# Fetching expert rows by an indirect DMA instead of gather matmuls, with gates on slots and pairwise sums in PSUM

## The chip, the core and the metric

One core of one Trainium2 chip runs the whole kernel. The metric is device time in microseconds (us) of one execution, less is better. The kernel is a Bass program: five engines run their own instruction streams and meet at semaphores. TensorE multiplies, VectorE, ScalarE and GpSimd work on SBUF and PSUM tiles, SyncE issues most of the loads.

## The reference, cut to what matters

One inference step of two transformer-like layers over T = 384 tokens (128 context tokens, 256 latent ones), model width D = 1024. Each layer has a dense part (one wide projection, three mixers, an output projection) and a mixture of experts. The change concerns the second:

```python
def grouped_moe(h, router_w, router_b, w_g, w_u, w_d):
    s = jax.nn.sigmoid(jnp.dot(h, router_w))
    # 16 experts in 4 groups: pick one group, then the top 2 experts in it
    ...
    gates = jnp.einsum('tk,tke->te', w, jax.nn.one_hot(eidx, N_EXPERTS))
    for e in range(N_EXPERTS):
        a = jax.nn.silu(h @ w_g[e]) * (h @ w_u[e])
        y = y + gates[:, e:e + 1] * (a @ w_d[e])
```

Each token goes to two of 16 experts, so an expert has 48 tokens on average. An expert's weights are 1024x512 (gate), 1024x512 (up) and 512x1024 (down) in float32: 6.3 MB.

## The kernel before, in words

**Precision.** Each float32 operand is split in two: a high part rounded to fp32r (TensorE's faster format) and a low part, the rest. A product is three matmuls (high x high, high x low, low x high), written by `mm3` (L524, its matmuls stand at L527).

**Weights.** A weight pair is a chunk of 2x128 rows by 512 columns (512 KB). SyncE loads it to one of six places of `raw` (L497). ScalarE writes the high part to `wxh` (L1660), VectorE (L2178) or GpSimd (L1763) the low part to `wxl`; that the low part is made frees the place in `raw`. An expert has 12 pairs: q = 0 to 3 gate, 4 to 7 up, 8 to 11 down. `POOL_Q` (L59) names those whose low part is GpSimd's: 2, 3, 8, 9. TensorE spends six matmuls of 512 columns on a pair, with the expert's tokens as stationary operand.

**Tokens of an expert.** The router gives each token of each expert a slot (0 to 127) or none. VectorE writes `pick` (L2184), a 0/1 matrix of 384 tokens by 128 slots: `iota` compared with `slot`. TensorE gathers by multiplying h2 (the normalized x, tokens on partitions, high and low parts) with `pick` (L1039): 48 matmuls of 256 columns for two experts at once. ScalarE and VectorE split the result into `xeT` (L1667, L2192). `turn_pick` transposes `pick` (L536 is the line of all transposes) and ScalarE copies it to `pickT` (L1673), with which the expert's output is put back to its tokens: `combine` (L1057), 12 matmuls an expert into PSUM banks 6 and 7, and VectorE adds gate times the result to `y` (L2209), six times an expert. If an expert has over 128 tokens a second pass runs; in this run it doesn't.

**Order.** Each engine's order is written out by hand, in `expert(...)` of each of the five programs; `expert_loop` (L370) unrolls two experts at each end and loops over four at a time between. On TensorE an expert is: q = 0 to 7, with a combine of the expert before after each q from 2 on; transposes of `ae` (= silu(gate) x up, L2232 on VectorE); `eaT`, its split (ScalarE L1687, VectorE L2237); then q = 8 to 11. The gathers of the next two experts stand around the transposes of `ae`: 12 ahead of them and 12 behind in an even expert, 24 behind them in an odd one, then a `turn_pick`. The last two experts have no gathers. The output of `down` is split to `oe` (ScalarE L1700, VectorE L2197).
On VectorE an expert is: picks (even experts), low parts 4 to 7 (q = 4, 5, 6, 7) with the additions to `y` between, `ae`, the last addition, low part 10, `eaT`, low part 11, `xeT` (odd experts), low parts of q = 0, 1 of the next expert, `oe`. On ScalarE: high parts 4 to 8, silu, 9 to 12, `eaT`, `xeT` (odd), `pickT`, 13 to 15, `oe`.

**Ahead of the loop.** h2 is made feature-major for the dense matmuls (hTh, hTl), and `back` (L993) transposes both parts back in 12 rounds, each copied out by ScalarE (L1637). Between stand pieces of the next layer's conditioning.

Of the kernel before, what the change touches and what calls it, by code (L numbers as in the profile page):

```python
# [24 lines left out]
P = 128  # L25
# [33 lines left out]
POOL_Q = (2, 3, 8, 9)  # L59
# [83 lines left out]
def bank_of(u):  # L143
# [20 lines left out]
AUX_ROUNDS = R_BACK + 4 * NT  # L164


PER = dict(
# [14 lines left out]
    pick_ready=NE, X_acc=NE, PT_acc=NE, PT_done=NE, xe_hi=NE, xe_ready=NE, silu_done=NE,  # L182
    a_done=NE, eT_acc=NE, eT_hi=NE, eT_ready=NE, out_hi=NE, out_ready=NE,
    comb_acc=6 * NE, comb_done=6 * NE, x_ready=NT,
# [14 lines left out]
def build(nc, io):  # L199
# [82 lines left out]
    xeT = place("xeT", [P, 2, KD, 2 * P], F32R, r_ya + 8192)  # L282
    xeT1 = place("xeT1", [P, 2, KD, P], F32R, r_uv)
    eaT = place("eaT", [P, 2, 4, P], F32R, r_uv + 8192)
    h2 = place("h2", [P, 2, NT, D], F32R, r_qk)
    y = place("y", [P, NT, D], F32, r_vv)
    pick = place("pick", [P, NT, 2, 2 * P], F32R, r_f)
    pick1 = place("pick1", [P, NT, P], F32R, r_f)
    pickT = place("pickT", [P, 2, NT, P], F32R, r_kc + 4096)
    oe = place("oe", [P, 2, D], F32R, r_ya)  # L290
# [6 lines left out]
    iota = place("iota", [P, P], F32)  # L297
# [36 lines left out]

    w_mod = io["w_mod"].rearrange("l k n -> (l k) n")
# [34 lines left out]
    def expert_loop(eng, expert):  # L370

        expert(0, 0, 0, first=True)
        expert(1, 1, 0)
        with eng.Fori(0, (NE - 4) // 4) as i:
            expert(i * 4 + 2, 0, 1)
            expert(i * 4 + 3, 1, 1)
            expert(i * 4 + 4, 0, 0)
            expert(i * 4 + 5, 1, 0)
        expert(NE - 2, 0, 1, last_pair=True)
        expert(NE - 1, 1, 1, last_pair=True, last_one=True)  # L380
# [37 lines left out]
    def sync_program(sp):  # L418
# [40 lines left out]
        for l in range(DEPTH):  # L459
# [25 lines left out]
            def expert(e, odd, pair, first=False, last_pair=False, last_one=False):  # L485
                for j in range(CHUNKS_EXPERT):
                    place = expert_chunk(l, 0, j)[0]
                    if first and j < RAW:
# [32 lines left out]
    def tensor_program(pe):  # L521
# [95 lines left out]
        for l in range(DEPTH):  # L617
# [332 lines left out]
            def logits(k):  # L950

                pe.wait_ge(sem("hT_ready"), at("hT_ready", l, KD + k + 1))
                if k == 0:
                    pe.wait_ge(sem("rw_ready"), 1)
                pe.matmul(ps[0:2 * NE, 4, 0:T], rwhl[:, k, :], hTh[:, k, :], start=k == 0, stop=False)
# [37 lines left out]
            def back(i):  # L993

                half, t, src = i // 6, i % 6 // 2, (hTh, hTl)[i % 2]
# [28 lines left out]
            for i in range(6, 12):  # L1024
                back(i)
                if more:
                    if i == 7:
                        part(10, 1)
                elif i == 8:
                    block_gate(blocks, 11, 1)  # L1030

            def gather(pair, half, bank, steps=(0, 1, 2, 3)):

                for i in steps:
                    k = 4 * half + i
                    o = ps[:, bank + i // 2, (i % 2) * 2 * P:(i % 2 + 1) * 2 * P]
                    for s in range(2):
                        for t in range(NT):
                            last = pe.matmul(o, h2[:, s, t, k * P:(k + 1) * P], pick[:, t, pair, :],  # L1039
                                             start=s == 0 and t == 0, stop=s == 1 and t == NT - 1)  # L1040
                if steps[-1] == 3:
                    last.then_inc(sem("X_acc"), 1)

            def turn_pick(pair, odd):
                for t in range(NT):
                    last = transpose(ps[:, 6, t * P:(t + 1) * P], pick[:, t, pair, odd * P:(odd + 1) * P].bitcast(F32))
                last.then_inc(sem("PT_acc"), 1)

            def combine(e, odd, c, after_first=False):

                t, half = c // 2, c % 2
                if c >= 2:
# [1369 lines left out]
```

## Time and profile before

| | |
|---|---|
| Median of 3 runs | 1882.32 us (1879.96 to 1884.48) |
| The profiled execution | 1880.12 us, span 1878.3 us |
| TensorE busy | 1735.3 us, 92% of the span |
| VectorE, ScalarE, GpSimd busy | 1139.8, 947.4, 773.5 us |
| Mean granted TensorE clock | 0.971 of full speed |
| HBM read | 348.3 MB |

The span is the time from the first to the last instruction of the profiled execution. The granted clock is 1.00 at 2.4 GHz and 0.50 at 1.2 GHz. In rows of the chain or of a timeline the columns are: start (us from the span's start), duration (us), engine, what it did. "x6" are six instructions put together. In brackets stands the idle time ahead of an instruction and what ended it. Matmuls are pipelined, so one of 0.39 us starts 0.23 us after the one before it.

### The profile page before, as it was taken

Reading aid. Unit: us, or ns where it says so; the run is one execution under the profiler, and the core shown is the slowest. Engines: PE = TensorE matmul, PEld = TensorE weight load, DVE = VectorE, ACT = ScalarE, POOL = GpSimd, SP = SyncE. Lnnn points to the kernel's source line nnn. Section 1 sums busy time; section 2 is a strip of 40 time slices with the busy share of each in tenths; the row PEclk is TensorE's granted clock in tenths of the full one; section 3 lists DMA queues with packets and bytes.
Section 4 is the critical chain, followed back from the end, with each engine's and each line's share of the span. In section 5 each row is a group of like instructions: output and inputs, shape, how many; then the busy total and the mean of one; then the engine's idle time right before and its main releaser. Section 6 shows DMA issues by size and latency. Waiting matters only on the chain.

```text
span 1878.3 us, 23795 instructions
## 1 busy us (share of the span) xinstructions
PE 1735.3 (92%) x8427; PEld 1361.0 (72%) x8427; DVE 1139.8 (61%) x1449; ACT 947.4 (50%) x1333; POOL 773.5 (41%) x301
## 2 busy tenths in 40 slices
PE   6999999999999999999959999999998899999996
PEld 2777778767667777877737787777775778777774
DVE  2325456633447888888762463675344688888885
ACT  2434354443457666666544344534534666666662
POOL 1344543435215444444425454434440444444442
PEclk9999999999889999999979999999997999999997
DMA  9743333343468777777837343334433578777783
GB/s 333 246 146 115 109 118 96 94 168 113 168 206 277 259 255 258 262 253 259 274 127 250 97 135 113 100 91 132 140 107 107 198 253 266 256 254 253 255 269 112
DMA packets 187335, 353.22 MB, mean 188 GB/s; under 512 B 13414, under 2 KB 19048, under 8 KB 187244
## 3 DMA queue, kind: packets, MB, share of 16 engines
q1 hardware_dynamic: 169056, 319.09, 52.1%
q10 hardware_dynamic: 18188, 32.92, 5.0%
q8 instruction: 57, 0.93, 0.2%
q14 instruction: 34, 0.28, 0.0%
HBM read 348.30 MB, written 3.67 MB: 187 GB/s over the span
## 4 chain that ended last, share of the span: by engine, by line
PE 75%; DVE 14%; issue 5%; ACT 4%; DMA 1%; DVEq 1%; POOL 0%; SPq 0%; ACTq 0%
PE ps L527 54%; PE ps L1039 5%; PE ps L536 4%; PE ps L1057 3%; DVE wxl L2178 3%; PE ps L555 2%; DVE y L2209 2%; PE ps L850 1%; DVE pick L2184 1%; ACT oe L1700 1%; PE ps L566 1%; PE ps L878 1%; PE ps L574 1%; PE ps L784 1%; DVE uv L1972 1%
## 5 line engine op out<-in xcount | busy, mean ns | idle before, releaser
L1753 POOL TENSOR_TENSOR wl<-raw,wh 128x1024 fp32r<-128x1024 f32 x168 | 407.9, 2432 | 560.3 <-ACT wh L1200 560.1
L1763 POOL TENSOR_TENSOR wxl<-raw,wxh 128x1024 fp32r<-128x1024 f32 x128 | 365.1, 2869 | 511.8 <-ACT wxh L1660 511.4
L1660 ACT ACTIVATE wxh<-raw 128x1024 fp32r<-128x1024 f32 x384 | 390.9, 1057 | 130.4 <-DMA raw<-w_e_down 92.8
L2178 DVE TENSOR_TENSOR wxl<-raw,wxh 128x1024 fp32r<-128x1024 f32 x256 | 376.2, 1496 | 15.0 <-ACT wxh L1660 14.8
L527 PE MATMUL ps<-wxh,xeT 128*128 128x512 f32 x1024 | 347.8, 391 | 4.0 <-POOL wxl L1763 3.4
L527 PE MATMUL ps<-wh,hTh 128*128 128x512 f32 x720 | 296.1, 411 | 10.6 <-POOL wl L1753 6.3
L1200 ACT ACTIVATE wh<-raw 128x1024 fp32r<-128x1024 f32 x168 | 176.2, 1055 | 238.3 <-PE ps L527 238.1
L527 PE MATMUL ps<-wh,hTl 128*128 128x512 f32 x720 | 284.7, 395 | 0.0
L527 PE MATMUL ps<-wl,hTh 128*128 128x512 f32 x720 | 284.0, 395 | 0.0
L527 PEld LDWEIGHTS ps<-wxh,xeT 128*128 128x128 f32 x1024 | 192.5, 188 | 48.2 <-issue 5.0
L527 PE MATMUL ps<-wxl,xeT 128*128 128x512 f32 x512 | 199.7, 390 | 0.0
L527 PE MATMUL ps<-wxh,eaT 128*128 128x512 f32 x512 | 167.7, 399 | 8.3 <-DVE eaT L2237 8.3
L527 PEld LDWEIGHTS ps<-wh,hTh 128*128 128x128 f32 x720 | 137.8, 191 | 44.9 <-POOL wl L1753 7.1
L527 PEld LDWEIGHTS ps<-wh,hTl 128*128 128x128 f32 x720 | 137.0, 190 | 30.1
L527 PEld LDWEIGHTS ps<-wl,hTh 128*128 128x128 f32 x720 | 137.8, 191 | 28.2 <-issue 0.5
L1057 PE MATMUL ps<-oe,pickT 128*128 128x512 f32 x384 | 124.5, 409 | 35.6 <-DVE y L2209 30.6
L2209 DVE SCALAR_TENSOR_TENSOR y<-ps,gate,y 128x512 f32<-128x512 f32 x180 | 131.5, 743 | 18.5 <-PE ps L1057 17.3
L527 PEld LDWEIGHTS ps<-wxh,eaT 128*128 128x128 f32 x512 | 96.9, 189 | 29.5 <-DVE eaT L2237 9.7
L1057 PEld LDWEIGHTS ps<-oe,pickT 128*128 128x128 f32 x384 | 70.0, 192 | 64.1 <-DVE y L2209 46.9
L527 PEld LDWEIGHTS ps<-wxl,xeT 128*128 128x128 f32 x512 | 96.2, 188 | 20.3 <-issue 0.2
L1039 PE MATMUL ps<-pick,h 128*128 128x256 f32 x768 | 103.5, 289 | 2.0 <-DVE xeT L2192 2.0
L2197 DVE TENSOR_TENSOR oe<-ps,oe 128x1024 fp32r<-128x1024 f32 x32 | 39.2, 1225 | 102.6 <-ACT oe L1700 102.6
(231 smaller groups left out, 2350.9 us busy)
## 6 DMA issues: line engine op xcount, KB each, us to landing
raw<-w_e_gate SPq DMA_DIRECT2D x128, 512.0 KB, 5.3
raw<-w_e_up SPq DMA_DIRECT2D x128, 512.0 KB, 4.3
raw<-w_e_down SPq DMA_DIRECT2D x128, 512.0 KB, 5.0
raw<-w_in SPq DMA_DIRECT2D x120, 512.0 KB, 3.7
own<-w_mod ACTq DMA_DIRECT2D x27, 1024.0 KB, 8.4
raw<-w_mod SPq DMA_DIRECT2D x42, 512.0 KB, 4.6
raw<-w_br_b SPq DMA_DIRECT2D x16, 512.0 KB, 3.8
raw<-w_out SPq DMA_DIRECT2D x16, 512.0 KB, 3.7
```

What stands on the lines that cost most here:

```text
L527: ins = pe.matmul(out, act_hl[i], w_hl[j], start=start and n == 0, stop=stop and n == 2)
L536: return pe.transpose(out, in_, ident[0:n, 0:n])
L555: last = pe.matmul(ps[32 * j:32 * j + 32, bank, :], cs[:, 4 * half + j, :], w[:, j, :], start=half == 0, stop=half == 1 and not (n in GATE ...
L1039: last = pe.matmul(o, h2[:, s, t, k * P:(k + 1) * P], pick[:, t, pair, :], start=s == 0 and t == 0, stop=s == 1 and t == NT - 1)
L1057: last = pe.matmul(ps[:, 6 + c % 2, :], pickT[:, odd, t, :], oe[:, s, half * W:(half + 1) * W], start=s == 0, stop=s == 1)
L1200: act.activation(wh[:, p % RING, :, :], raw[:, c % RAW, :, :], ACT.Copy).then_inc(sem("hi_done"), 1)
L1660: act.activation(wxh[:, q % RING_MOE, :, :], raw[:, place, :, :], ACT.Copy).then_inc(sem("hi_done"), 1)
L1753: pool.tensor_tensor(wl[:, p % RING, :, :], raw[:, PAIR_CHUNK[p] % RAW, :, :], wh[:, p % RING, :, :].bitcast(F32), ALU.subtract).then_inc( ...
L1763: pool.tensor_tensor(wxl[:, q % RING_MOE, :, :], raw[:, expert_chunk(l, 0, q)[0], :, :], wxh[:, q % RING_MOE, :, :].bitcast(F32), ALU.subt ...
L2178: dve.tensor_tensor(wxl[:, q % RING_MOE, :, :], raw[:, expert_chunk(l, 0, q)[0], :, :], wxh[:, q % RING_MOE, :, :].bitcast(F32), ALU.subtr ...
L2197: dve.tensor_tensor(oe[:, 1, :].rearrange("p (b n) -> p b n", b=2), ps[:, 4:6, :], oe[:, 0, :].bitcast(F32).rearrange("p (b n) -> p b n", ...
L2209: dve.scalar_tensor_tensor(dst, ps[:, 6 + c % 2, :], gate[:, t, bass.ds(e, 1)], dst, ALU.mult, ALU.add).then_inc(sem("comb_done"), 1)
```

## The change

1. Rows by DMA: h2 is put to a DRAM tensor `h2_rows`, each row 1024 features and the token's 16 gates. GpSimd fetches the 128 rows of an expert to `xg` by an indirect DMA with the row numbers `slot_index`; slots without token point behind the end and are skipped. TensorE transposes the fetched rows (8 of 128x128), and they are split to `xeT`, for one expert at a time.
2. The row numbers come from `token_sums`: three matmuls of `pick` with the tokens' numbers (2 columns), which VectorE reads (`slot_rows`). `pickT` is now made by VectorE from them, without a transpose.
3. Gates: each slot's gate comes with its row (`own_gate`) and is applied where `down`'s output is split to `oe`. So two experts' outputs can be summed in PSUM, and VectorE adds to `y` six times for two experts.
4. `POOL_Q` is (3, 9); low parts 2 and 8 go to VectorE. The loops unroll four experts at each end; GpSimd's is unrolled whole.
5. h2 is turned back in 6 rounds: 8 matmuls against an identity sum high and low part in PSUM.

```diff
-POOL_Q = (2, 3, 8, 9)
+POOL_Q = (3, 9)
...
-AUX_ROUNDS = R_BACK + 4 * NT
+AUX_ROUNDS = R_BACK + 2 * NT
+ROW = D + NE
+NO_TOKEN = 2 * T
...
+    xg = place("xg", [P, 2, ROW], F32, r_qk + 12288)
...
+    h2_rows = nc.dram_tensor("h2_rows", (T, ROW), F32).ap()
...
@@ tensor_program, read-back of h2 @@
                 for k in range(4):
-                    last = transpose(out[:, k * P:(k + 1) * P], src[:, 4 * half + k, t * P:(t + 1) * P].bitcast(F32))
+                    for s, src in enumerate((hTh, hTl)):
+                        last = pe.matmul(out[:, k * P:(k + 1) * P], src[:, 4 * half + k, t * P:(t + 1) * P], ident_r[:, :],
+                                         start=s == 0, stop=s == 1)
...
@@ tensor_program, loop @@
+            def token_sums(e, k, out):
+                pe.wait_ge(sem("pick_ready"), at("pick_ready", l, 1) + e)
+                for t in range(NT):
+                    last = pe.matmul(out, pick[:, k % 2, t, :], tokens_r[:, t, :], start=t == 0, stop=t == NT - 1)
+                last.then_inc(sem("idx_acc"), 1)
+
+            def turn_rows(k, half, bank):
+                for i in range(4):
+                    last = transpose(ps[:, bank, i * P:(i + 1) * P], xg[:, k % 2, half * W + i * P:half * W + (i + 1) * P])
+                return last
...
+                    if q == (3 if first else 1) and not ends:
+                        token_sums(e + 2, k, ps[:, 0, 0:2])
+                    if q >= 2 and k % 2 == 0 and not start:
...
+                        combine(e * 3 + (q - 2 - 6), q - 2, (0, 1))
...
+                    if q == 6 and not last_one:
+                        if not ends:
+                            pe.wait_ge(sem("idx_ready"), at("idx_ready", l, 3) + e)
+                        rows_landed(e + 1, k + 1)
+                        turn_rows(k + 1, 0, 0)
+                        turn_rows(k + 1, 1, 1).then_inc(sem("X_acc"), 1)
...
                 pe.wait_ge(sem("a_done"), at("a_done", l, 1) + e)
...
                 last.then_inc(sem("eT_acc"), 1)
-                if not last_pair:
-                    if odd:
-                        gather(1 - pair, 1, 2)
-                    else:
-                        gather(1 - pair, 0, 0, steps=(2, 3))
...
                 pe.wait_ge(sem("eT_ready"), at("eT_ready", l, 1) + e)
...
@@ scalar_program, loop @@
+                expert_hi(e, 9)
+                if not last_one:
+                    act.wait_ge(sem("X_acc"), at("X_acc", l, 3) + e)
+                    act.activation(xeT[:, (k + 1) % 2, 0, :, :], ps[:, 0:2, :].rearrange("p b (k n) -> p (b k) n", n=P), ACT.Copy
+                                   ).then_inc(sem("xe_hi"), 1)
+                for q in range(10, 12 if last_one else 13):
                     expert_hi(e, q)
                 act.wait_ge(sem("eT_acc"), at("eT_acc", l, 1) + e)
...
+                act.wait_ge(sem("xe_ready"), at("xe_ready", l, 2) + e)
                 act.wait_ge(sem("pair_used"), used_at(l, e, PAIRS_EXPERT - 1))
...
+                act.activation(oes[k % 2][:, 0, :].rearrange("p (b n) -> p b n", b=2), ps[:, 4:6, :], ACT.Identity,
+                               scale=slot_gate[:, k:k + 1]).then_inc(sem("out_hi"), 1)
...
@@ gpsimd_program @@
+            def fetch_rows(e, k):
+                pool.wait_ge(sem("idx_ready"), at("idx_ready", l, 1) + e)
+                pool.indirect_dma_start(xg[:, k % 2, :], None, h2_rows[:, :],
+                                        bass.IndirectOffsetOnAxis(ap=slot_index[:, k % 4:k % 4 + 1], axis=0),
+                                        bounds_check=last_row, oob_is_err=False).then_inc(sem(f"gathered{k % 2}"), 16)
+
+            def expert(e, k):
                 for q in POOL_Q:
...
+                    if q == POOL_Q[0] and e < NE - 2:
+                        fetch_rows(e + 2, k + 2)
...
@@ vector_program, loop @@
+                if not ends:
+                    make_pick(e + 2, k)
                 expert_lo(e, 3)
                 expert_lo(e, 4)
+                if not ends:
+                    slot_rows(e + 2, k + 2, ps[:, 0, 0:1])
...
                 for c in range(5):
                     expert_lo(e, 5 + c)
+                    added(c)
...
                 dve.tensor_tensor(ae[:, :], ps[:, 3, :], sg[:, :], ALU.mult).then_inc(sem("a_done"), 1)
+                added(5)
+                if not last_one:
+                    dve.wait_ge(sem("xe_hi"), at("xe_hi", l, 3) + e)
+                    own_gate(e + 1, k + 1)
+                    dve.tensor_tensor(xeT[:, (k + 1) % 2, 1, :, :], ps[:, 0:2, :].rearrange("p b (k n) -> p (b k) n", n=P),
+                                      xeT[:, (k + 1) % 2, 0, :, :].bitcast(F32), ALU.subtract).then_inc(sem("xe_ready"), 1)
                 expert_lo(e, 10)
                 dve.wait_ge(sem("eT_hi"), at("eT_hi", l, 1) + e)
...
                 expert_lo(e, 11)
+                turned_pick(e, k)
                 if not last_one:
                     for q in range(12, 15):
                         expert_lo(e, q)
```

## Rows read from the trace of the kernel before

**Rows 1.** The page: part 1 (busy us, share, instructions), part 4 (chain).

```profile
PE 1735.3 (92%) x8427; PEld 1361.0 (72%) x8427; DVE 1139.8 (61%) x1449; ACT 947.4 (50%) x1333; POOL 773.5 (41%) x301
...
PE 75%; DVE 14%; issue 5%; ACT 4%; DMA 1%; DVEq 1%; POOL 0%; SPq 0%; ACTq 0%
```

**Rows 2.** Two pairs of experts: window, us, busy by engine, clock, DMA share, GB/s.

```profile
592.14:641.42 49.28, 46.31 (x233) 38.46 (x232) 40.72 (x43) 31.09 (x34) 22.28 (x8) 1.00 0.76 254
740.50:788.12 47.62, 46.02 (x232) 38.52 (x232) 39.07 (x43) 31.09 (x34) 23.89 (x8) 1.00 0.79 263
```

**Rows 3.** The chain inside one pair of experts: start, us, what.

```profile
641.42 2.88 PE ps L1039 x24
644.30 0.33 PE ps L536 x3
644.63 5.51 PE ps L527 x24
...
667.35 1.43 PE ps L1039 x12
668.78 0.44 PE ps L536 x4
...
680.54 0.45 PE ps L1057 x2
680.99 1.36 PE ps L527 x6
```

**Rows 4.** Timeline of VectorE in the same pair.

```profile
651.22 1.23 DVE L2197 TENSOR_TENSOR oe<-ps,oe 128x1024 fp32r<-128x1024 f32 x1 [2.33 <-ACT oe L1700]
652.36 2.22 DVE L2184 TENSOR_SCALAR pick<-iota,slot 128x128 fp32r<-128x128 f32 x6
654.50 2.35 DVE L2178 TENSOR_TENSOR wxl<-raw,wxh 128x1024 fp32r<-128x1024 f32 x2
...
657.43 3.32 DVE L2178 TENSOR_TENSOR wxl<-raw,wxh 128x1024 fp32r<-128x1024 f32 x1
...
667.00 0.69 DVE L2232 TENSOR_TENSOR ae<-ps,sg 128x512 f32<-128x512 f32 x1 [0.57 <-PE ps L527]
...
669.89 0.69 DVE L2237 TENSOR_TENSOR eaT<-ps,eaT 128x512 fp32r<-128x512 f32 x1 [0.40 <-ACT eaT L1687]
```

**Rows 5.** Timeline of ScalarE in the same pair.

```profile
644.34 1.03 ACT L1667 ACTIVATE xeT<-ps 128x1024 fp32r<-128x1024 f32 x1 [1.36 <-PE ps L1039]
...
645.63 2.96 ACT L1660 ACTIVATE wxh<-raw 128x1024 fp32r<-128x1024 f32 x3
```

**Rows 6.** Timeline of GpSimd in the same pair.

```profile
657.26 5.73 POOL L1763 TENSOR_TENSOR wxl<-raw,wxh 128x1024 fp32r<-128x1024 f32 x2 [3.75 <-ACT wxh L1660]
```

**Rows 7.** Waits of the same pair: us in total, times, longest.

```profile
PE ps L1057 <- DVE y L2209: 3.0, 2, 1.8
```

**Rows 8.** Last experts, ahead of `down` and `down`: us, TensorE, weight loads, clock.

```profile
931.89:934.85 2.96, 0.82 (x6) 1.00 0.86 289
934.85:940.60 5.75, 5.74 (x24) 1.00 0.67 209
1847.54:1850.50 2.96, 0.82 (x5) 1.00 0.00 0
1850.50:1857.86 7.36, 7.35 (x24) 0.77 0.00 0
```

**Rows 9.** Timeline between router and first expert, layer 0, all engines.

```profile
521.26 0.95 PE L566 MATMUL ps<-sel,modrow 128*128 128x2 f32 x8
...
536.27 0.15 DVE L2169 TENSOR_SCALAR flag<-cnt 128x1 int32<-128x1 f32 x1
...
536.47 1.27 DVE L2184 TENSOR_SCALAR pick<-iota,slot 128x128 fp32r<-128x128 f32 x6
...
552.08 0.50 PE L527 MATMUL ps<-wxh,xeT 128*128 128x512 f32 x1
```

**Rows 10.** DMA issues: count, KB each, median us to landing.

```profile
new_v<-vv ACTq DMA_DIRECT2D x2, 512.0 KB, 4.0
```

More of the change, by code:

```diff
@@ L163 @@
 R_BACK = R_LOGITS + 1
-AUX_ROUNDS = R_BACK + 4 * NT
+AUX_ROUNDS = R_BACK + 2 * NT
+ROW = D + NE
+NO_TOKEN = 2 * T
+COMBINED = 6 * (NE // 2 + 1)
 PER = dict(
@@ L370, in expert_loop, with is_expert @@
     def expert_loop(eng, expert):
[L372 to L380, printed above, removed]
+        for e in range(4):
+            expert(e, e)
+        with eng.Fori(0, (NE - 8) // 4) as i:
+            for k in range(4):
+                expert(i * 4 + (4 + k), k)
+        for e in range(NE - 4, NE):
+            expert(e, e % 4)
+    def is_expert(e, n):
+        return isinstance(e, int) and e == n
     landed = [sem(f"chunk_landed{i}") for i in range(RAW)]
@@ L1023, in tensor_program @@
             last.then_inc(sem("slot_acc"), 1)
[L1024 to L1036, printed above, removed]
-                    for s in range(2):
[L1038 to L1052, printed above, removed]
-                    pe.wait_ge(sem("comb_done"), at("comb_done", l, c - 1) + e * 6)
-                elif c == 1 and not after_first:
-                    pe.wait_ge(sem("comb_done"), at("comb_done", l, 0) + e * 6)
-                for s in range(2):
-                    last = pe.matmul(ps[:, 6 + c % 2, :], pickT[:, odd, t, :],
-                                     oe[:, s, half * W:(half + 1) * W], start=s == 0, stop=s == 1)
-                last.then_inc(sem("comb_acc"), 1)
@@ L1061, in expert @@
-            def expert(e, odd, pair, first=False, last_pair=False, last_one=False):
-                rows = slice(odd * P, (odd + 1) * P)
-                if not odd and not first:
+            if more:
+                part(10, 1)
+                block_gate(blocks, 10, 0)
+            else:
+                block_gate(blocks, 11, 1)
+            def token_sums(e, k, out):
[3 more added lines that the diff above has]
+                last.then_inc(sem("idx_acc"), 1)
@@ L1065, in expert @@
+            def expert(e, k):
+                first, last_one = is_expert(e, 0), is_expert(e, NE - 1)
+                ends = isinstance(e, int) and e >= NE - 2
+                start = isinstance(e, int) and e < 2
+                if not first:
                     pe.wait_ge(sem("xe_ready"), at("xe_ready", l, 2) + e)
@@ L2209, in combine @@
[L2209 to L2218 removed]
+                dve.wait_ge(sem("comb_acc"), at("comb_acc", l, 1) + count)
@@ new lines, in combine, with expert @@
+                if write:
+                    dve.tensor_copy(dst, ps[:, 6 + c % 2, :]).then_inc(sem("comb_done"), 1)
+                else:
+                    dve.tensor_tensor(dst, ps[:, 6 + c % 2, :], dst, ALU.add).then_inc(sem("comb_done"), 1)
+            def expert(e, k):
+                first, last_one = is_expert(e, 0), is_expert(e, NE - 1)
+                ends = isinstance(e, int) and e >= NE - 2
+                start = isinstance(e, int) and e < 2
+                if not ends:
+                    make_pick(e + 2, k)
```

263 lines of the change are left out of this document (131 added, 132 removed).

## The prediction

> **What bounds the kernel now.** I read the page first: TensorE is busy for 92% of the span and carries 75% of the chain that ended last, VectorE 14% [rows 1]. The time is TensorE's, so each wait that TensorE does not cover is time. The expert loops are the stage that the change touches, some 390 us of each layer, the first from 552 us on [rows 9]. The table by stage shows their beat: two experts take 49.3 us (seven pairs of each loop are alike; one in four is 1.7 us shorter), at full granted clock [rows 2].
>
> The chain inside a pair prices TensorE's work [rows 3]: six 512-column matmuls (one weight pair) 1.36 us, 24 of them 5.51; two combine matmuls 0.45; 24 gather matmuls 2.88, 12 of them 1.43; four transposes of `ae` 0.44; three of `pick` 0.33. A pair of experts is 144 weight matmuls 32.8, 24 combines 5.4, 48 gathers 5.75, transposes 0.88 + 0.66: 45.5 us. The other 3.8 us are waits. The waits of the pair name the largest: TensorE before a combine for VectorE's `y`, 3.0 us [rows 7]. Its cause is in VectorE's and GpSimd's timelines: a low part (`wxl`) takes 1.22 us, but 3.32 where it starts behind a GpSimd one of the same kind [rows 4, 6], and `y` queues behind it.
>
> **What goes from TensorE.** 48 gathers and 6 pick transposes a pair: 5.75 + 0.66 = 6.4 us. What comes: 16 transposes of fetched rows at 0.11 (from the four in 0.44) = 1.8, and 2x3 tiny matmuls of two columns. For these the nearest row is eight with 2 columns in 0.95 us at most [rows 9]: 0.12 each, 0.7. The combines stay: 24 a pair, only summed in PSUM, so that VectorE has 6 additions to `y` instead of 12. TensorE's work is 45.5 - 6.4 + 2.5 = 41.6 us. If waits stayed at 3.8, the pair would take 45.4 and the kernel lose some 58 us. They don't stay, since the gathers were also the cover of two handovers.
>
> **The cover that is gone.** Between the last `up` matmul (q = 7) and the first `down` matmul stands a chain: VectorE `ae` 0.69, four transposes 0.44, ScalarE `eaT` high 0.6, VectorE `eaT` low 0.69 [rows 4]. Now 24 gathers stand in it. In experts 14 and 15 no gather does, and all four of them (two stand in the rows) show the price: 2.96 us from the end of the matmuls to the first `down` matmul, of which TensorE fills 0.44 to 0.77 [rows 8]. After the change every expert is like this, and more is queued in it. VectorE has `ae`, (even experts) the last `y` 0.66, the gate copy 0.1 (the one-column `flag` takes 0.15, overlapped in part [rows 9]), `xeT` low 1.22 (the shape of `oe` low [rows 4]; it stood behind `eaT` before), `wxl` of q = 10 1.15, and only then `eaT`. ScalarE now waits with `xeT` high 1.02 [rows 5] for the row transposes that stand after q = 6, and has high parts 10, 11, 12 behind it (2.96 for three [rows 5]) before `eaT` high.
>
> I write down one expert of each kind from the first matmul. End of the old expert: ScalarE `oe` high to 1.2, VectorE `oe` low to 2.5, three picks to 3.15 (six take 1.27 undisturbed [rows 9]; 2.22 in [rows 4], where GpSimd's op stood in the way). TensorE has q = 0, 1 done at 2.73 and now waits there for the picks: a new wait of 0.47, then the token sums to 3.6.
> - Odd expert (no combine): q = 2 to 6 at 10.4, row transposes 11.3, q = 7 12.7. VectorE `ae` to 13.6, transposes to 14.07; ScalarE: `xeT` 11.5 to 12.5, three high parts to 15.45, `eaT` to 16.0; VectorE `xeT` to 14.8, q = 10 to 15.9, `eaT` to 16.73. `down` starts at 16.8, ends at 22.25.
> - Even expert: each of q = 2 to 7 has four combine matmuls (0.90) behind it: q = 6 and rows at 15.9, q = 7 and the last combine at 18.15. `ae` is ready by then; transposes to 18.64; VectorE: `y` 18.97, gate copy 19.1, `xeT` 20.25, q = 10 21.4, `eaT` 22.0. `down` to 27.54.
>
> Together 49.8 us, against 49.2 (a mean of the six pairs from 592 to 887 us): +0.6 a pair, +8 us over some 14 pairs. The gain of 3.9 us a pair has gone into new waits.
>
> **VectorE, GpSimd, DMA beside it.** GpSimd gives two of four low parts to VectorE: per pair 4x1.15 = +4.6, the transposed picks 2x0.4 (an estimate from 0.277 for a third of the columns), six `y` fewer -4.0, small writes 0.6: VectorE has about 40 us of 49.8, and the places where it is behind are those above. GpSimd's two left (q = 3, 9) fall in the middle of VectorE's low parts, where it has 1 to 2 us of slack in both kinds of expert; the wait for `y` of [rows 7] I therefore take as gone. The issue of the indirect DMA has no row here. Bounds: nothing, or as much as GpSimd can hide. It is free from about 1 us of an expert to 8, the second low part must be ready at 18 to 23, so up to 8 us are hidden; I take it at nothing. Rows are used an expert later than they are asked for. It costs 0 with this cover, and one for one beyond it. Bytes: 12.6 MB of weights a pair plus under 1.1 MB of rows in 49.8 us are some 270 GB/s, against 263 carried now by the shorter pair [rows 2]: hidden, with chunks asked for earlier than now.
>
> **The clock.** In the last expert of layer 1 the clock fell behind the 2.96 us: 24 `down` matmuls took 7.36 instead of 5.5 us, at a mean granted clock of 0.77, so partly at the lower of the two levels (1.2 GHz). In the last expert of layer 0 the same stretch left it at 1.00, and 24 took 5.75 [rows 8]; so it did in expert 14 of both layers. So one in four fell at 2.96 us, and a fall costs 1.85. The new stretches are 4.1 (odd) and 3.9 us (even), a third longer, in 30 experts. Between one in four and each, I take one in two: 15 falls less the one there is, 14x1.85 = +26 us. The Trainium skill (TensorE: Matmul & The Clock Gate, Part 4: PE-mode transpose) says that transposes don't count as busy for the clock in the way matmuls do; by that rule the four transposes don't break the stretch and the row transposes ahead of q = 7 add to it, and the sum would lean to more falls. No row here isolates it.
>
> **Around the loops.** Six read-backs of h2 instead of twelve on ScalarE, then 3 writes of 512 KB to DRAM and the gates, the two fetches, transposes, split. Nearest row of a write: `new_v` 4.0 us to landing [rows 10]. From the slots (536.4 us) [rows 9]: writes landed 538.5, slots' rows known 541, fetch 3, transposes and split 3: first expert at some 548 instead of 552; in layer 1 likewise 3.5 earlier, and the first picks don't meet GpSimd there. Together -9 us, between 0 and -14. The Trainium skill (DMA: Bandwidth & Descriptors, Anatomy of one DMA, SWDGE path) gives a fixed 2.0 us per DMA from GpSimd; by it the fetch would be 2 to 3 us, which would leave the sum as it is.
>
> **Sum.** On the profiled execution (1880.1 us, span 1878.3): -9 + 8 + 26 = +25, 1905. The median of the runs is 2 us above it, so 1907.
>
> **Rivals.**
> - *The clock falls about every time, and VectorE's `oe` low is late.* 29x1.85 = +54: 1935. VectorE has 7 us of work between `eaT` and `oe` low against TensorE's 5.5 + ScalarE's 1.05; if the low part of q = 14 meets GpSimd's q = 3 (they start within 0.2 us of each other), picks and token sums come 0.8 later, in half the experts +12: 1947. For it: the stretch is longer than any that fell. Against: three of four held. 0.20.
> - *The handover is as short as in experts 14 and 15* (faster): if `xeT` and the high parts fit in before `ae`, the stretch is 2.96, 1.0 us less in 28 experts, and fewer clocks fall (one in four, +13): 1882 - 1 - 28 + 13 = 1866; without falls 1853. It decides from the point at which ScalarE's `eaT` follows its transposes at once. For it: that is what [rows 8] show; against: the new queue orders. 0.18.
> - *No fall, waits as computed*: 1882 - 9 + 8 = 1881, no change. 0.12.
> - *Forecast*: falls in a quarter to three quarters of the experts, 1894 to 1920. 0.50.
>
> The measurement can tell 0.2% (3.8 us) from no change. Slower: 0.50 + 0.20 + 0.03 = 0.73; within: 0.06; faster 0.18 + 0.03 = 0.21. The range reaches from the faster rival's 1866 to between the ends of the clock rival, 1942; the likeliest case alone is 1894 to 1920.
>
> **What would show it.** Right: stretches of about 4 us with four transposes between q = 7 and `down`, in every expert; TensorE waiting for `eaT` as its largest wait, for `y` no more; the wait before the token sums; the granted clock of the loops clearly under 1.00; TensorE's work 41 to 42 us a pair at full clock. Wrong: clock 1.00 throughout with pairs under 49 us (then the faster rival), ScalarE waiting for DMA most of the time (then bytes bound it), or GpSimd's issue over 8 us.

## The result, and the profile after

The changed kernel takes 1969.95 us (median of 4 runs, 1953.08 to 1974.10) against 1881.94 for the kernel before on the same chip: a ratio of 1.045, interval 1.039 to 1.051. That is 63 us above the predicted 1907 and outside the range. The profiled execution took 1967.64 us, its span is 1965.8.

The page of the changed kernel, part 1 (busy us, share, instructions), the granted clock of part 2, and part 4 (the chain), against [rows 1]:

```profile
PE 1751.2 (89%) x7915; PEld 1349.6 (69%) x7915; DVE 1110.5 (56%) x1559; ACT 922.7 (47%) x1293; POOL 680.9 (35%) x269
...
PEclk6999999999788998888979999999996999988898
...
PE 76%; DVE 13%; ACT 4%; issue 3%; DMA 2%; DVEq 0%; ACTq 0%; POOL 0%; SPq 0%
```

TensorE has 512 instructions fewer and is busy for 16 us longer, so its instructions take longer in the mean. The row of the clock (each digit is the mean granted clock of 49 us, in tenths) has an 8 in six of the nine slices over the first expert loop. Over the whole loops the granted clock is 0.91 and 0.91, where the kernel before has 1.00 and 0.99. The table by stage for one pair of experts, the counterpart of [rows 2], and for its two blocks of 24 `down` matmuls (window, us, TensorE, weight loads, VectorE, ScalarE, GpSimd, granted clock, DMA share, GB/s):

```profile
683.82:738.36 54.54, 47.37 (x198) 37.51 (x199) 37.53 (x49) 29.84 (x32) 17.43 (x6) 0.91 0.71 238
683.82:692.31 8.49, 8.49 (x25) 6.76 (x26) 4.83 (x5) 2.12 (x2) 1.83 (x1) 0.65 0.78 254
708.96:716.34 7.38, 7.38 (x25) 5.91 (x26) 4.73 (x5) 2.20 (x3) 1.74 (x1) 0.77 0.71 239
```

A pair takes 54.54 us, not 49.28. The `down` matmuls, 5.75 at full clock [rows 8], take 8.49 after an even and 7.38 after an odd expert, at mean clocks of 0.65 and 0.77. Between the two blocks the clock of this pair is 1.00. What stands ahead of them, in TensorE's timeline (start, us, what, idle time before it and what ended it; first the odd, then the even expert):

```profile
705.95 0.66 PE L552 MATMUL ps<-ident,ae 128*128 128x128 f32 x4 [0.85 <-DVE ae L2256]
708.96 0.49 PE L543 MATMUL ps<-wxh,eaT 128*128 128x512 f32 x1 [2.35 <-DVE eaT L2265]
...
734.53 0.66 PE L552 MATMUL ps<-ident,ae 128*128 128x128 f32 x4
738.36 0.79 PE L543 MATMUL ps<-wxh,eaT 128*128 128x512 f32 x1 [3.18 <-DVE eaT L2265]
```

These are the two stretches that the prediction put at 4.1 and 3.9 us; with the four transposes in them they take 3.86 and 3.83 us. The chain inside the odd expert shows what is late in its stretch, in the order of [rows 3] (start, us, what):

```profile
705.20 0.10 DVE ae L2256
...
705.95 1.13 DVE xeT L2261
707.09 1.13 DVE wxl L2197
708.22 0.62 DVE eaT L2265
708.84 0.12 issue
708.96 7.38 PE ps L543 x24
```

`xeT` low and the low part of q = 10 stand ahead of `eaT` low on VectorE, as the schedule said. In ScalarE's timeline `eaT` high waits behind `xeT` high and three high parts, and on GpSimd the fetch is new:

```profile
703.76 1.03 ACT L1690 ACTIVATE xeT<-ps 128x1024 fp32r<-128x1024 f32 x1 [3.41 <-PE ps L552]
704.68 2.94 ACT L1674 ACTIVATE wxh<-raw 128x1024 fp32r<-128x1024 f32 x3
707.52 0.59 ACT L1695 ACTIVATE eaT<-ps 128x512 fp32r<-128x512 f32 x1
...
696.90 5.15 POOL L1768 DMA_INDIRECT xg<-h_rows,slot_index  x1 [4.02 <-DVE slot_token L2210]
...
720.92 1.74 POOL L1768 DMA_INDIRECT xg<-h_rows,slot_index  x1 [3.92 <-DVE slot_token L2210]
```

The waits of the whole kernel (us in total, times, longest). The wait of TensorE for `y` in [rows 7] has left the list; this is the largest one on TensorE now:

```profile
PE ps L543 <- DVE eaT L2265: 87.0, 32, 4.1
...
PE ps L1053 <- DVE pick L2203: 11.7, 27, 0.9
```

The span in five stages, cut at the first expert matmul of a layer and at the combine that ends its loop, as TensorE's timelines give them (differences to the kernel before in brackets). The third column belongs to the first experiment below.

| stage | before | changed | changed, stretch filled |
|---|---|---|---|
| to the first expert | 552.1 | 554.6 (+2.6) | 556.2 (+4.1) |
| experts, layer 0 | 390.9 | 434.5 (+43.7) | 399.4 (+8.5) |
| between | 525.2 | 527.4 (+2.3) | 532.6 (+7.4) |
| experts, layer 1 | 392.1 | 431.8 (+39.6) | 399.8 (+7.7) |
| the rest of the span | 18.1 | 17.5 (-0.6) | 16.7 (-1.4) |
| span | 1878.3 | 1965.8 (+87.5) | 1904.7 (+26.4) |

The loss is in the two loops, 83 of 87.5 us. A second count agrees on the clock's part of it: against 5.75 us, the 32 blocks of 24 `down` matmuls are 64.8 us too long in all. Twelve of them, all behind even experts, take 8.3 to 8.6 us; the other 20 take 7.1 to 7.4, four of these behind even experts.

### The profile page after: what moved, and what is told of

Same layout as the page of the kernel before. It is cut to its first block, busy times and chain, and to the rows that moved or that the text cites. A ratio compares the mean times of both kernels' runs of the same rounds, so it can differ in the third digit from the quotient of the medians.

```text
span 1965.8 us, 22029 instructions
## 1 busy us (share of the span) xinstructions
PE 1751.2 (89%) x7915; PEld 1349.6 (69%) x7915; DVE 1110.5 (56%) x1559; ACT 922.7 (47%) x1293; POOL 680.9 (35%) x269
## 4 chain that ended last, share of the span: by engine, by line
PE 76%; DVE 13%; ACT 4%; issue 3%; DMA 2%; DVEq 0%; ACTq 0%; POOL 0%; SPq 0%
PE ps L543 58%; PE ps L1073 5%; PE ps L552 3%; PE ps L571 2%; DVE wxl L2197 2%; DVE xeT L2261 2%; PE ps L866 1%; DVE eaT L2265 1%; PE ps L1016 1%; DVE pick L2203 1%; PE ps L894 1%; ACT oe_even L1702 1%; ACT oe_odd L1702 1%; PE ps L1053 1%; PE ps L582 1%
## 5 line engine op out<-in xcount | busy, mean ns | idle before, releaser
L2197 DVE TENSOR_TENSOR wxl<-raw,wxh 128x1024 fp32r<-128x1024 f32 x320 | 402.3, 1281 | 10.5 <-ACT wxh L1674 10.4
L1775 POOL TENSOR_TENSOR wxl<-raw,wxh 128x1024 fp32r<-128x1024 f32 x64 | 169.3, 2645 | 471.6 <-ACT wxh L1674 471.2
L543 PE MATMUL ps<-wxh,eaT 128*128 128x512 f32 x512 | 215.9, 501 | 87.0 <-DVE eaT L2265 87.0
L543 PEld LDWEIGHTS ps<-wxh,eaT 128*128 128x128 f32 x512 | 126.9, 248 | 126.0 <-DVE wxl L2197 48.0
L1768 POOL DMA_INDIRECT xg<-h_rows,slot_index x32 | 101.7, 3177 | 217.1 <-DVE slot_token L2210 216.5
L543 PE MATMUL ps<-wxl,eaT 128*128 128x512 f32 x256 | 124.0, 484 | 0.0
L1690 ACT ACTIVATE xeT<-ps 128x1024 fp32r<-128x1024 f32 x30 | 30.8, 1028 | 148.5 <-PE ps L552 148.5
L2228 DVE TENSOR_TENSOR y<-ps,y 128x512 f32<-128x512 f32 x96 | 65.6, 688 | 35.1 <-PE ps L1073 33.4
L543 PEld LDWEIGHTS ps<-wxl,eaT 128*128 128x128 f32 x256 | 64.8, 253 | 15.1
```

The lines of the kernel that those rows point to most:

```text
L543: ins = pe.matmul(out, act_hl[i], w_hl[j], start=start and n == 0, stop=stop and n == 2)
L1768: pool.indirect_dma_start(xg[:, k % 2, :], None, h2_rows[:, :], bass.IndirectOffsetOnAxis(ap=slot_index[:, k % 4:k % 4 + 1], axis=0), boun ...
L1775: pool.tensor_tensor(wxl[:, q % RING_MOE, :, :], raw[:, expert_chunk(l, 0, q)[0], :, :], wxh[:, q % RING_MOE, :, :].bitcast(F32), ALU.subt ...
L2197: dve.tensor_tensor(wxl[:, q % RING_MOE, :, :], raw[:, expert_chunk(l, 0, q)[0], :, :], wxh[:, q % RING_MOE, :, :].bitcast(F32), ALU.subtr ...
L2228: dve.tensor_tensor(dst, ps[:, 6 + c % 2, :], dst, ALU.add).then_inc(sem("comb_done"), 1)
```

## The experiments

The theory after the comparison: the new order leaves TensorE without work for 3.2 us ahead of `down`, and this hole lowers its clock in every expert, not in every second. The rivals: VectorE's larger share of low parts sets the pair; or the clock falls for another reason (the new instructions, the fetches) and the hole costs only its own length. Unless told otherwise, a kernel is the changed one with one edit. How many of the blocks of 24 `down` matmuls are long (7.1 to 8.6 us, not some 5.75) is read from TensorE's timeline.

### Fill the stretch with useless work

```diff
+                fname, fvalue = lo_at(l, e, 8)
+                pe.wait_ge(sem(fname), fvalue)
+                pe.wait_ge(sem("silu_done"), at("silu_done", l, 1) + e)
+                for _ in range(3 if k % 2 else 0):
+                    pe.matmul(ps[:, 2, :], xeT[:, k % 2, 0, 0, :], wxh[:, 2, 0, :], start=True, stop=True)
                 pe.wait_ge(sem("a_done"), at("a_done", l, 1) + e)
                 ...
                 last.then_inc(sem("eT_acc"), 1)
+                for _ in range(10):
+                    pe.matmul(ps[:, 2, :], xeT[:, k % 2, 0, 0, :], wxh[:, 2, 0, :], start=True, stop=True)
                 pe.wait_ge(sem("eT_ready"), at("eT_ready", l, 1) + e)
```

The two added waits protect what the useless matmuls read and overwrite.

> The changed kernel with matmuls of no use (512 columns, to PSUM bank 2, which is free then) in the stretch between the last up matmul and the first down matmul: 3 before the transposes of ae in odd experts, 10 behind them in all. Nothing needed is left out. Clock theory: the stretch of some 4 us without matmuls makes the granted clock fall, and that costs 1.9 us in an odd and 3.0 us in an even expert; with the stretch filled the clock of the loops is 1.00, 24 down matmuls take 5.5 us instead of 7.4 and 8.5, a pair of experts 50 us instead of 54.5, the kernel some 1900 us. Rival (the clock falls for another reason, or the pair is long through its queues and transfers): the added work can only lengthen, 1968 us or more.

Measured: 1906.06 us, ratio 1.013 (1.010 to 1.016). The pair in the table by stage, and the filled stretch of an odd expert in TensorE's timeline (L1127 is the filling):

```profile
725.67:775.70 50.03, 48.28 (x221) 38.50 (x222) 37.43 (x49) 29.87 (x32) 18.39 (x6) 1.00 0.77 260
```

```profile
745.07 0.66 PE L552 MATMUL ps<-ident,ae 128*128 128x128 f32 x4 [0.17 <-DVE ae L2263]
745.48 2.56 PE L1127 MATMUL ps<-wxh,xeT 128*128 128x512 f32 x10
747.99 0.51 PE L543 MATMUL ps<-wxh,eaT 128*128 128x512 f32 x1
```

The handover is as long as in the changed kernel (2.9 us from the transposes of `ae` to `down`, against 3.0), nothing was taken off VectorE or ScalarE, TensorE has 23 matmuls more in a pair, and the kernel is 64 us faster. No block is long (0 of 32) and the clock of the pair is 1.00. So the hole costs its length and, behind it, 4.5 us of clock a pair (54.54 - 50.03), and the clock does not fall for the new instructions or the fetches, which are all still there.

### Fill it with transposes

The same with `transpose(ps[:, 2, 0:P], ident[:, :])`, 6 ahead and 21 behind.

> As the run with useless matmuls, but the stretch is filled with transposes of the identity (128 columns, 0.11 us each): 6 before those of ae in odd experts, 21 behind them. If any instruction of TensorE holds the clock: some 1900 us, clock 1.00. If transposes don't hold it, as the Trainium skill has it (TensorE: Matmul & The Clock Gate, Part 4: PE-mode transpose): falls as before, 1960 to 1980 us.

Measured: 1905.63 us, ratio 1.014 (1.009 to 1.018). The same pair:

```profile
725.67:775.70 50.03, 48.26 (x247) 39.66 (x246) 37.40 (x49) 29.88 (x32) 18.37 (x6) 1.00 0.79 260
```

In this stretch transposes keep the clock as well as matmuls do: clock 1.00, again no long block. The Trainium skill (TensorE: Matmul & The Clock Gate, Part 4: PE-mode transpose) says of a transpose that "it doesn't count as PE-busy the same way". Here the measurement decides against it.

### Fill half of it

```diff
                 last.then_inc(sem("eT_acc"), 1)
+                for _ in range(5):
+                    pe.matmul(ps[:, 2, :], xeT[:, k % 2, 0, 0, :], wxh[:, 2, 0, :], start=True, stop=True)
                 pe.wait_ge(sem("eT_ready"), at("eT_ready", l, 1) + e)
```

> Adds 5 useless matmuls of 512 columns behind the activation's transposes in every expert, and none ahead of them: half of the earlier cover (10 and 3). They take 1.1 us of the stretch before the down matmuls, so that TensorE's wait there is about 2.1 us in even experts and 0.85 and 1.3 us in odd ones. If any hole lowers the clock: all down matmuls stay at 8.5 and 7.4 us, 1970 us. If the length of the hole decides, as the variant with the late splits suggests (holes of about 2.0 and of 0.85 and 1.5 us, a quarter to a third of the down matmuls long): a third to a half of them are long, a pair of 50.5 to 52.5 us and a kernel of 1915 to 1940 us. If the cover need not be whole: as with 10 and 3, 1906 us.

Measured: 1918.83 us, ratio 1.019 (1.015 to 1.024). An even expert in TensorE's timeline, with one of the long blocks behind it in the chain (start, us, what):

```profile
672.71 1.09 PE L1122 MATMUL ps<-wxh,xeT 128*128 128x512 f32 x4
675.81 0.61 PE L543 MATMUL ps<-wxh,eaT 128*128 128x512 f32 x1 [2.02 <-DVE eaT L2267]
```

```profile
675.81 7.34 PE ps L543 x24
```

8 of 32 blocks are long, all behind even experts: seven behind holes of 1.9 to 2.0 us, of which there are 14, and one behind a hole of 2.8 us, at the first expert of layer 1. None of the 16 behind odd experts is long (0.85 us ahead of the transposes and 1.2 behind them, or less). That is a quarter of all, at the lower end of the expectation. So the hole is not all or nothing: in the changed kernel every block was long behind 3.1 to 3.2 us, here half of them are behind 2.0. Five matmuls of 0.22 us in every expert bought 51 us.

### VectorE's share to GpSimd

```diff
-POOL_Q = (3, 9)
+POOL_Q = (2, 3, 8, 9)
```

The fetch stays behind the low part of q = 3, as in the changed kernel.

> Nothing is left out. GpSimd forms four low parts of an expert's sixteen in place of two, VectorE so many fewer; the work of TensorE and its order are those of the changed kernel. If VectorE's load sets the pair (its low parts late, so that the activation and its low part come late): the two stretches before the down matmuls shrink, a pair falls from 54.5 to about 51 us and the kernel from 1970 to 1910 us. If the clock and the order of the handover set it: the stretches, and the down matmuls of 8.5 and 7.4 us, stay, and the kernel takes 1960 to 1975 us. Slower than that if GpSimd's larger share comes late: two more low parts of 5.7 us each in every expert of 27 us, beside the fetch of 1 to 5 us.

Measured: 1967.65 us, ratio 1.046 (1.041 to 1.051), the changed kernel's own time. In the loops VectorE's part of the pair fell from 37.5 to 35.3 us and the pair stayed:

```profile
692.90:747.50 54.60, 47.40 (x201) 37.52 (x199) 35.32 (x45) 29.87 (x33) 25.81 (x11) 0.91 0.73 237
```

TensorE's wait for `eaT` stayed (85.1 us in 32 times, against 87.0). 31 of 32 blocks are long. The load of VectorE is not the cause; what is queued ahead of `eaT` is left, and the next run moves a part of it.

### Undo the queue: `xeT` behind `eaT`

```diff
                 for q in range(10, 12 if last_one else 13):
                     expert_hi(e, q)
                 act.wait_ge(sem("eT_acc"), at("eT_acc", l, 1) + e)
                 act.activation(eaT[:, 0, :, :], ...).then_inc(sem("eT_hi"), 1)
+                if not last_one:
+                    act.wait_ge(sem("X_acc"), at("X_acc", l, 3) + e)
+                    act.activation(xeT[:, (k + 1) % 2, 0, :, :], ...).then_inc(sem("xe_hi"), 1)
```

On ScalarE the split stood ahead of q = 10 to 12; on VectorE `own_gate` and `xeT` low move behind `eaT` and q = 11 in the same way.

> The changed kernel with the split of the next expert's rows (xeT high on ScalarE; gate copy and xeT low on VectorE) moved behind eaT, as it stood before the change; the row transposes stay behind q = 6. Queue theory (my prediction's step): the stretch shortens from 4 to 3 us, 2 us a pair or 32 in all, whatever the clock does. Clock: if a stretch of 3 us makes it fall one time in four, as in the kernel before, a pair takes 48.8 us and the kernel 1878; if every stretch of 3 us still makes it fall, 51.5 us and 1920. If the two queue places are not what holds eaT: 1968.

Measured: 1910.97 us (10 runs), ratio 1.013 (1.010 to 1.017). The holes shrink to 0.85 and 1.5 us in odd and 2.0 us in even experts, 11 of 32 blocks are long, and a pair takes 48 to 51 us. The queue theory holds: TensorE's wait for `eaT` falls from 87.0 us to 57.8, where 32 us less were expected. The clock gives more: the blocks are 17.4 us too long in all, not 64.8. The work that moved meets VectorE later: TensorE waits up to 1.6 us for the picks ahead of the token sums, where it waited 0.4 to 0.5, and 19.1 us in all, not 11.7. So the time lies between the two clock cases (1878 and 1920), although the blocks were long nearly as seldom as the better one has it. The traces do not say where all of the rest is; the profiled execution, at 1903 us, was one of the faster ones.

### And the row transposes into the stretch

The same, and the eight row transposes of the next expert move from behind q = 6 to behind the transposes of `ae`, ahead of the wait for `eT_ready`: useful work as cover.

> As the run with the split behind eaT, and the eight row transposes too are moved from behind q = 6 to behind the transposes of ae, so that they fill 0.87 us of the stretch. Clock held: 46 us a pair, 1834 us in all. Clock falling every time: 50.7 us a pair, some 1895. Against the run without this move: 0.9 us an expert or 28 us less, if the clock does the same in both. Rival: the rows' transposes come so late that xeT isn't ready for the next expert, then no gain, and TensorE waits for xeT.

Measured: 1880.21 us (10 runs), ratio 0.999 (0.997 to 1.002): the kernel before again. A pair in the table by stage, and the three waits of TensorE in it in its timeline:

```profile
673.89:722.12 48.23, 42.99 (x199) 34.48 (x199) 39.65 (x49) 30.79 (x33) 19.50 (x6) 1.00 0.81 269
```

```profile
695.31 0.49 PE L543 MATMUL ps<-wxh,eaT 128*128 128x512 f32 x1 [1.36 <-DVE eaT L2260]
705.28 0.49 PE L1053 MATMUL ps<-tokens_r,pick 128*128 128x2 f32 x3 [1.50 <-DVE pick L2203]
...
722.12 0.49 PE L543 MATMUL ps<-wxh,eaT 128*128 128x512 f32 x1 [1.11 <-DVE eaT L2260]
```

Eight transposes, 0.9 us, put where TensorE had nothing to do, are worth 31 us over the variant without them: 5 long blocks, not 11, and four of the five belong to the first or last expert of a loop, behind holes of 1.7 to 3.9 us. The fifth stands behind 0.85 and 1.87 us. The clock held nearly everywhere and the kernel still did not come to 1834 us, because the pair did not shrink to 46: TensorE waits 39.5 us in all for `eaT` and 21.8 ahead of the token sums.

### Everything that fits into the stretch

The row transposes stand between q = 7 and the transposes of `ae`; the token sums (in bank 2) and, in even experts, the last combine stand behind those. VectorE's `slot_rows` and the last `y` go behind `eaT`, and GpSimd fetches for the next expert, behind q = 3, not for the one after.

```diff
+                if not last_one:
+                    rows_landed(e + 1, k + 1)
+                    turn_rows(k + 1, 0, 0)
+                    turn_rows(k + 1, 1, 1).then_inc(sem("X_acc"), 1)
                 pe.wait_ge(sem("a_done"), at("a_done", l, 1) + e)
                 ...
                 last.then_inc(sem("eT_acc"), 1)
+                if not ends:
+                    token_sums(e + 2, k, ps[:, 2, 0:2])
+                if k % 2 == 0 and not start:
+                    combine(e * 3 + (5 - 6), 5, (0, 1))
                 pe.wait_ge(sem("eT_ready"), at("eT_ready", l, 1) + e)
```

> Nothing is left out of the computation. The next expert's row transposes stand between the last up matmul and the activation's transposes; the token sums and the last combine stand behind them; the splits of the fetched rows come behind the activation's own on ScalarE and VectorE; GpSimd fetches for the next expert and not for the one after. If the clock followed only from the stretch in which TensorE has nothing to do, and work moved into it is work taken off the path: TensorE waits about 1.2 us in an odd and 0.3 us in an even expert (against 3.2 and 3.2 in the changed kernel), the down matmuls stay at 5.5 to 5.8 us in all experts, a pair takes 43 to 46 us unless the weights' transfers bound it, and the kernel 1790 to 1850 us. If the pair is bound by VectorE or by the transfers of the weights (12.6 MB a pair): a pair of 47 to 48 us and a kernel of 1865 to 1880 us, no better than the variant that moves the row transposes alone (1880 us).

Measured: 1901.91 us, ratio 1.010 (1.006 to 1.014), worse than either expectation. Behind the even experts it came out as planned (0.2 us of hole in the ordinary pairs, and one long block, behind the 4.0 us at the first expert of layer 1). Behind the odd ones it did not: 14 of 16 blocks are long, and a pair takes 50.4 us. ScalarE's timeline says why:

```profile
704.20 0.79 PE L543 MATMUL ps<-wxh,eaT 128*128 128x512 f32 x1 [3.86 <-DVE eaT L2261]
```

```profile
700.45 1.06 ACT L1676 ACTIVATE wxh<-raw 128x1024 fp32r<-128x1024 f32 x1 [0.30 <-DMA raw<-w_e_down]
701.81 1.06 ACT L1676 ACTIVATE wxh<-raw 128x1024 fp32r<-128x1024 f32 x1 [0.30 <-DMA raw<-w_e_gate]
702.77 0.58 ACT L1693 ACTIVATE eaT<-ps 128x512 fp32r<-128x512 f32 x1
```

The transposes of `ae` were done at 700.1 us. `eaT` high was queued behind the splits of chunks 11 and 12, and 12 is the next expert's first chunk, whose transfer had just landed. So the queue that is part of a 2.4-us hole in the changed kernel became part of one of 3.9. That the transfer comes late because the work around it became faster is likely, but no run isolates it.

### The same with `eaT` ahead of the late chunk

```diff
-                for q in range(10, 12 if last_one else 13):
-                    expert_hi(e, q)
+                expert_hi(e, 10)
                 act.wait_ge(sem("eT_acc"), at("eT_acc", l, 1) + e)
                 act.activation(eaT[:, 0, :, :], ...).then_inc(sem("eT_hi"), 1)
+                expert_hi(e, 11)
```

TensorE's and GpSimd's orders are those of the section before. Chunk 12 goes behind `xeT`; VectorE forms `eaT` low ahead of the low part of q = 10.

> Nothing is left out. The variant with the stretch filled by rows, token sums and the last combine, with one thing more: ScalarE splits the activation right behind chunk 10 and no longer behind chunks 11 and 12 (chunk 12 belongs to the next expert, whose transfer lands late), and VectorE forms the activation's low part ahead of chunk 10's. In that variant TensorE waited 3.9 us for it in odd and 0.2 us in even experts, behind the split of the late chunk. If that queue was the cause: a wait of about 1.2 us in odd experts, down matmuls of 5.5 to 5.8 us in all, a pair of 46 to 48 us in place of 50.5, and a kernel of 1835 to 1870 us. If the transfer itself bounds the pair (a chunk of gate weights landed 6.7 us after its issue, on the chain once a pair): the wait moves to the next expert's gate matmuls and the kernel stays at 1890 to 1905 us.

Measured: 1854.37 us, ratio 0.986 (0.982 to 0.989), faster than both kernels. 47 us lie between this run and the one before; its two moves, on ScalarE and on VectorE, were not tried one by one. A pair, and its odd and even handover in TensorE's timeline:

```profile
666.02:711.93 45.91, 42.75 (x199) 34.53 (x199) 40.98 (x49) 30.35 (x34) 14.57 (x6) 1.00 0.81 282
```

```profile
687.77 0.49 PE L543 MATMUL ps<-wxh,eaT 128*128 128x512 f32 x1 [1.26 <-DVE eaT L2260]
711.93 0.49 PE L543 MATMUL ps<-wxh,eaT 128*128 128x512 f32 x1 [0.22 <-DVE eaT L2260]
```

These are the waits that the expectation named, and this is one of the shorter pairs: they take 44.6 to 49.1 us, 46.7 in the mean. 3 of 32 blocks are long, all behind odd experts. TensorE also has a new wait, 1.7 us once a pair for a low part of VectorE. The longest pair (711.93 to 761.04 us) has a chain that runs through a transfer, and behind the late chunk 10 a hole of 2.56 us and a long block:

```profile
725.01 7.79 DMA raw<-w_e_down
732.91 1.06 ACT wxh L1676
733.96 0.49 ACT eaT L1692
734.48 0.70 DVE eaT L2260
```

Next to the 282 GB/s of the pair above, this suggests that the weights are close behind the engines now; no run tests it.

The same two moves on the variant with the row transposes alone:

> Nothing is left out. The same two moves on ScalarE and VectorE in the variant that moves the row transposes alone behind the activation's (1880 us, TensorE's waits before the down matmuls 0.86 and 1.36 us in odd, 1.11 us in even experts, a pair of 48.2 us). If the wait follows the two queues: about 0.5 us less of it in each expert, few or no long down matmuls, a pair of 46.5 to 47.5 us and a kernel of 1850 to 1870 us. If the transfers bound the pair: 1875 to 1885 us, no change.

Measured: 1872.89 us (10 runs), ratio 0.995 (0.993 to 0.997), between the two expectations. The waits behind the transposes of `ae` fell from 1.1 to 1.4 us to some 0.6, one block of 32 is long, and the wait ahead of the token sums grew from 21.8 us in all to the first of these rows (the second is the wait for `eaT`, 39.5 before):

```profile
PE ps L1053 <- DVE pick L2203: 37.6, 27, 1.5
PE ps L543 <- DVE eaT L2259: 20.2, 32, 1.4
```

The wait for VectorE's next product took back 15.8 of the 19.3 us that were won; in the faster variant the token sums stand in the stretch and do not meet it.

## Why the prediction was wrong

The direction held, and so did the mechanism: cover taken away, a clock that falls behind the hole. The sizes did not. The 63 us between 1907 and 1970 are three terms of the sum; each is read against the stage table.

- **The clock, +26 forecast, about +67 measured** (83.3 in the loops less 16.2 with the stretch filled; the count by blocks says 65 less the 1.6 of the kernel before). This is the step that failed, in two parts. The larger is the rate, "I take one in two": all 32 blocks were long. The smaller is the price, "a fall costs 1.85". That took 7.36 against the 5.5 of the chain; against the 5.75 of the same kind of row it is 1.6. So it was behind odd experts (7.38 - 5.75), but 2.7 behind 12 of the 16 even ones (8.49 - 5.75), at a clock of 0.65. Together 4.4 a pair, which is what filling the stretch gave back (54.54 - 50.03 = 4.5), and 2.0 in the mean of the 32. The stretch itself was computed well, 4.1 and 3.9 us against 3.86 and 3.83. What failed was to scale a rate and a price measured at 2.96 us to a stretch a third longer by halving the distance between 1 in 4 and 1 in 1. The rival with a fall every time had the rate right and the price a little low: 29x1.85 = 54. Why the clock comes back later behind some holes stays open: the length of the hole alone does not say it (the last section has the rows).
- **The schedule of a pair, +8 forecast, +16 measured.** The pair with the stretch filled is the clean test: 50.05 us against the forecast 49.8 and 49.2 before. The waits are where the schedule put them: picks 0.4 (forecast 0.47), `ae` 0.85 (0.9), no wait for `y`. Fourteen times 0.85 are 12 us; the other 4 lie, at least in part, at the ends of the loops, where the kernel before had no gathers for a next expert (45.9 us from the `down` block of expert 12 to that of expert 14, against 49.1 in the filled variant). The forecast counted 14 equal pairs.
- **Around the loops, -9 forecast, +4 measured.** The first fetch was put at 3 us behind its issue. In layer 0 the slots' rows were known at 546 us, 5 us later than forecast. 3.5 of these lie ahead of the slots themselves (`flag` at 539.7, not 536.3), which the forecast left where they were: the read-back of h2, item 5 of the change, stands ahead of them on TensorE at a lower clock than before, though TensorE is busy all the time (window, us, TensorE, clock, DMA share, GB/s; first the kernel before, then the changed one):

```profile
530.00:540.00 10.00, 9.75 (x63) 0.81 0.35 108
530.00:540.00 10.00, 10.00 (x50) 0.50 0.62 212
```

  The rest is the token sums, which wait in TensorE's queue behind the modulation's matmuls. In layer 1 TensorE has nothing to do beside the fetch, and the chain shows its price; the row transposes behind it take 1.94 us, at a clock of 0.50, not the 0.87 that eight take in the loop:

```profile
1507.52 6.33 DMA xg<-h_rows,slot_index
1513.85 0.14 issue
1513.98 1.94 PE ps L552 x8
```

  The prediction had no row for an indirect transfer, and 3 us was too little: the fetches of the changed kernel take 4.4 us to landing at least. This term was read from the traces alone; no experiment isolates it, and with the filled stretch it came out at +10, so it is known to some 6 us.

Right, by the marks that the prediction set itself: stretches of about 4 us, TensorE's largest wait that for `eaT`, none for `y`, the wait before the token sums, the clock under 1.00. TensorE's work came close: the pair of the faster variant has it at full clock, 42.75 us, against 41.6 forecast and the 41 to 42 of the mark; the same column has 46.31 for the pair before, which the forecast counted as 45.5. GpSimd's fetch was hidden in the loops: 1.0 to 5.2 us inside the 8 us that were reckoned. Of the rivals, the short handover would have needed `eaT` high at once behind its transposes, and ScalarE's timeline shows `xeT` and three high parts ahead of it. With `xeT` alone moved the kernel takes 1911 us, not that rival's 1866; with `eaT` ahead of the late high parts, and the row transposes in the stretch as well, 1854 and 1873.

## What to carry to other kernels

Work taken from the busiest engine is a gain only where that engine has other work at that moment: before removing it, list what stands in each handover afterwards, and where TensorE would be left idle for a few microseconds, price the clock behind it as well as the hole. A rate read from a few events at one length of hole is no basis for a longer one; take the full fall as the likely case and leave the lower rate to the range. Then look for the work that can move into the hole (here transposes, token sums and a combine of other experts), and for what the late operand is queued behind on the engines that make it: with a chunk whose transfer lands late ahead of it in ScalarE's order, and a low part ahead of it in VectorE's, the kernel took 47 us more than without them.

## What the runs showed of the hardware

- Holes of TensorE and the blocks of 24 matmuls behind them (5.75 us at full clock). Changed kernel, 3.1 to 3.2 us unbroken: long in all 14 cases, 8.4 to 8.6 us in 11 of them, 7.3 to 7.4 in three. 0.85 and 2.3 us with four transposes between: 7.2 to 7.4, every time. 1.9 to 2.0 us: long in 7 of 14 (half filled) and 4 of 14 (`xeT` behind `eaT`). 0.85 and 1.2: none of 14; 0.85 and 1.4 to 1.7: 4 of 14. Filled: none of 32.
- These lengths give how often the clock falls, not whether it does or for how long. The run with four low parts on GpSimd has one block at full clock behind 3.10 us; the changed kernel has the same hole with a block of 8.5 us and, a little longer, with one of 7.35. Where the hole was 3.9 us, the blocks took 7.3 to 8.6. In TensorE's timeline, first the run on GpSimd, then the changed kernel twice:

```profile
628.75 0.50 PE L543 MATMUL ps<-wxh,eaT 128*128 128x512 f32 x1 [3.10 <-DVE eaT L2265]
629.25 0.79 PE L543 MATMUL ps<-wxh,eaT 128*128 128x512 f32 x1 [3.10 <-DVE eaT L2265]
955.57 0.52 PE L543 MATMUL ps<-wxh,eaT 128*128 128x512 f32 x1 [3.11 <-DVE eaT L2265]
```

- Useless matmuls in the stretch make the changed kernel 3% faster (1906.1 us against 1970.0), and transposes of the identity do the same (1905.6).
- A busy TensorE can be at the low clock: from 525 to 535 us, in the read-back of h2 and the matmuls between, the granted clock is 0.50 in the changed kernel and 0.50 to 0.58 in its nine variants, 0.56 in the kernel before; from 535 to 545 us it is 0.50 in all ten and 1.00 in the kernel before. What makes the difference there was not tested.
- Issuing an indirect DMA of 128 rows keeps GpSimd for 1.0 to 5.2 us. In the changed kernel it took 5.15 in every second expert of a loop, beside four low parts of VectorE in a row, and 1.74 in the others, 3.18 in the mean; with four low parts on GpSimd 4.0 in place of 5.15; in the fastest variant, where it is issued for the next expert, 1.35 in the mean. GpSimd's spans are rough, and no run isolates what makes the difference:

```profile
L1768 POOL DMA_INDIRECT xg<-h_rows,slot_index x32 | 101.7, 3177 | 217.1 <-DVE slot_token L2210 216.5 <-issue 0.6
```

```profile
L1770 POOL DMA_INDIRECT xg<-h_rows,slot_index x32 | 43.1, 1346 | 114.1 <-DVE slot_token L2212 109.3 <-issue 2.2
```
